# First mixer split by token tile: tile 0 ahead of the first expert gather, tile 1 beside it

## The edit

The heads' phase computes tile 0 alone. What tile 1 needs of it (keys, values, its queries, gates, decay) is kept in buffers that outlive the phase, and the first half of tile 1's output gate is made at that phase's end. Tile 1's heads, output gate, output product, norm and queries come in the phase of the search, behind tile 0's search, with rows of pass 0 between VectorE's steps. Tile 0's search goes by quarters (2 heads, 32 rows) where it went by halves, and VectorE starts on rows after the second quarter. The first 14 weights use six slots, three of which lie in the row slots; the first gathers wait for the query weights in them to be read. The weights of the output product stay in their slots until tile 1 has used them.

```diff
+        early_slot = {"a_gate": 0, "a_q": 1, "a_k": 2, "a_v0": 3, "a_v1": 4, "a_og0": 5, "a_og1": 0, "keys0": 4, "a_out0": 1,
+                      "a_out1": 2, "peer_q0_0": 3, "peer_q0_1": 5, "peer_q0_2": 4, "peer_q0_3": 5}
...
-            slot_no.append(n % RING if not last_gather else (n - last_gather[0] + RING) % (RING + MORE))
+            if n < len(early_slot):
+                slot_no.append(early_slot[key])
+            elif not last_gather:
+                slot_no.append((n - len(early_slot)) % RING)
...
         # issue_gathers
                     for c in range(PICKS):
-                        if table == "u" and c == PICKS // 2:
-                            pool.wait_ge(picks_ready, 2 * (TT * l + tt) + 2)
+                        if table == "u" and c % (PICKS // pieces_of(n)) == 0:
+                            pool.wait_ge(picks_ready, picked(n) + c // (PICKS // pieces_of(n)) + 1)
+                        if n == 0 and c in (0, 4, 8):
+                            pool.wait_ge(*released[place[("peer_q0_0", "peer_q0_2", "peer_q0_3")[c // 4]]])
                         issue(n, c)
+        def pieces_of(n):
+            return 4 if n == 0 else 2
...
         # mlstm, TensorE: heads of tile 0 alone, one piece of its output gate in each
-                        mul(b[:, 0:T], sh, NM, True, True).then_inc(bank_ready(f"w{h}"), 1)
-                        output_gate(GATE_PIECES[i][0])
+                        mul(b[:, 0:P], sel[:, h * P:(h + 1) * P], NM[:, 0:P], True, True).then_inc(bank_ready(f"w{h}"), 1)
...
+                        output_gate_part(0, i // 4, i % 4)
...
                 pe_keys(PE, "0")
+                for part in range(4):
+                    output_gate_part(1, 0, part)
                 pe_turn(PE, "yt", Y, "y_ready", tiles=(0,))
...
         # second_heads, VectorE (new)
+                for i in range(MH + 1):
+                    gather_some(2)
+                    if i < MH:
+                        h = i
...
+                        V.scalar_tensor_tensor(PT[h % 2][:, :], result(f"s{h}")[:, 0:T], MQK ** -0.5, WT[h % 2][:, :], ALU.mult, ALU.mult).then_inc(bank_free(f"s{h}"), 1)
+                    if i >= 1:
+                        h = i - 1
+                        V.wait_ge(bank_free(f"n{h}"), turn(f"n{h}"))
+                        V.bn_stats(BST[:, h % 2, :], y1(h)).then_inc(*tick("dve_step"))
+                        gather_some(1)
+                        V.wait_ge(*now("dve_step"))
+                        V.bn_aggr(MV1[:, h, :], BST[:, h % 2, :]).then_inc(*tick("dve_step"))
...
+                V.wait_ge(*nth("second_normed", MH))
+                V.tensor_tensor(Y[:, 1, :], Y[:, 1, :], OG1[:, :], ALU.mult).then_inc(*tick("second_ready"))
+                gather_some(1)
+                V.wait_ge(*now("second_ready"))
...
         # picks
                 for g in range(4):
-                    if g == 2 and early:
-                        pick_half(tt, 0)
-                        dve_residual_half(1, 1)
-                        dve_first_norm(1)
...
-                    if early and g == 2:
+                    if early:
+                        pick_piece(tt, g)
+                    if early and g == 1:
                         V.wait_ge(*nth("x_copied", 2))
                         gather_begin(0)
...
         # dve_first_norm
-                dve_token_norm(tt, f"a_ln{tt}")
+                dve_token_norm(tt, f"a_ln{tt}", beside=tt)
...
         # peer_route, TensorE
-                    pe_turn(PE, "yt", Y, None, tiles=(1,))
                     pe_vector("g00", "a_ln0g")
                     pe_vector("b00", "a_ln0b")
...
-                    second_out(0)
+                    for part in range(4):
+                        output_gate_part(1, 1, part)
...
-                    if l == 0 and e == 1:
-                        second_out(1)
-                        pe_vector("g00", "a_ln1g")
-                        pe_vector("b00", "a_ln1b")
                 for tt in tiles[1:]:
+                    second_on_tensor()
+                    pe.wait_ge(*nth("second_ready", 1))
+                    pe_turn(PE, "yt", Y, None, tiles=(1,))
...
+                    for cb in range(2):
+                        pe_rows(PE, slot_of(f"a_out{cb}"), f"o{cb}1", XT, 1, 0, 512)
+                        weight_read(f"a_out{cb}", f"o{cb}1")
+                    pe_vector("g00", "a_ln1g")
+                    pe_vector("b00", "a_ln1b")
                     for i in range(2):
                         pe.wait_ge(bank_free(f"a_ln{tt}b{i}"), turn(f"a_ln{tt}b{i}"))
                     pe_turn(PE, "xt", X, None, tiles=(tt,))
...
         # peer_route, VectorE
                     dve_first_norm(0)
-                    dve_residual_half(1, 0)
                 gather_some(10)
                 picks(tiles[0])
+                if l == 0:
+                    second_on_vector()
+                    dve_residual_half(1, 0)
+                    dve_residual_half(1, 1)
+                    dve_first_norm(1)
```

More of the change, by code:

```diff
@@ L545, in _ @@
                         sp.wait_ge(*released[before[-1]])
-                    elif n >= RING:
+                    if before and n >= last_gather[0] > before[-1] and slot_no[n] >= RING:
                         sp.wait_ge(row_used, dve_used(len(passes) - 1))
@@ L582, in act_keys, with mlstm_kept @@
                 copy(A, KEYT[:, 4 * g:4 * g + 4, :], b[:, :].rearrange("p (k n) -> p k n", k=4)).then_inc(bank_free(f"kt{g}"), 1)
[L584 to L590, removed]
+        def mlstm_kept(st):
+            return {
+                "KT": sb("KT", [P, MH // 2, T], F32, st), "VA": sb("VA", [P, TT, MH, MV + 1], F32, st),
+                "QT1": sb("QT1", [P, MH // 2, P], F32, st), "NM": sb("NM", [MH, T], F32, st),
+                "GTS": sb("GTS", [P, TT, MH], F32, st), "EMS": sb("EMS", [P, TT, MH], F32, st),
+                "OG1": sb("OG1", [P, D], F32, st), "WT": [sb(f"WT{i}", [P, T], F32, st) for i in range(2)],
+                "PT": [sb(f"PT{i}", [P, T], F32, st) for i in range(2)], "DN1": sb("DN1", [P, MH], F32, st),
+                "MV1": sb("MV1", [P, MH, 2], F32, st), "BST1": sb("BST1", [P, 2, 6], F32, st),
+                "VR1": sb("VR1", [P, 4, MH], F32, st),
+            }
@@ new lines, in output_gate_part @@
+        def output_gate_part(tt, cb, part):
+            name, w = f"og{cb}{tt}", slot_of(f"a_og{cb}")
+            if part == 0:
+                job(name, hold=True)
+                if turn(name) > 1:
+                    PE.wait_ge(bank_free(name), turn(name) - 1)
+            for k in range(2 * part, 2 * part + 2):
+                last = mul(result(name)[:, :], XT[:, k, tt * P:(tt + 1) * P], w[:, k, :], k == 0, k == KD - 1)
+            if part == 3:
+                held.discard(jobs[name][0])
+                last.then_inc(bank_ready(name), 1)
+                if tt == 1:
+                    weight_read(f"a_og{cb}", name)
@@ L591, in mlstm @@
+        def mlstm(block, st, KEYT, kept):
+            KT, VA, QT1, NM, GTS, EMS, OG1, WT, PT = (kept[k] for k in ("KT", "VA", "QT1", "NM", "GTS", "EMS", "OG1", "WT", "PT"))
+            NM = NM[:, :]
+            QT0 = sb("QT0", [P, MH // 2, P], F32, st)
+            OG0 = sb("OG0", [P, D], F32, st)
+            GA = sb("GA", [MH, 7, T], F32, st)
+            IG, GF, LN, CUM, GM, MM, NMT = (GA[:, i, :] for i in range(7))
             ONE8 = sb("ONE8", [MH, T], F32, st)
             GTOK = sb("GTOK", [P, TT, 2 * MH], F32, st)
-            GTS = sb("GTS", [P, TT, MH], F32, st)
@@ L594, in mlstm @@
[L594 to L601, removed]
+            DN = sb("DN", [P, MH], F32, st)
+            BST = sb("BST", [P, 6], F32, st)
@@ L602, in mlstm @@
+            MV2 = sb("MV2", [P, MH, 2], F32, st)
+            VR = sb("VR", [P, MH], F32, st)
+            NMR = sb("NMR", [P, MH], F32, st)
             sel = con("sel", MH)
-            GATE_PIECES = [((0, 1), (2, 3))] + [((2 * h + 2,), (2 * h + 3,)) for h in range(1, 7)] + [((), ())] * 2
-            GATE_TAKEN = {1: ("og00",), 2: ("og01",), 4: ("og10",), 6: ("og11",)}
             @block.tensor
@@ L644, in _ @@
                     weight_read(f"a_v{cb}", f"v{cb}1")
[L646 to L663, removed]
                 pe.wait_ge(S("first_in"), 32)
@@ L727, in _ @@
                 logsig_steps(LN, "gate")
[L728 to L732, removed]
+                for i in range(2):
+                    A.wait_ge(bank_ready(f"q{i}"), turn(f"q{i}"))
+                    b = pair(result(f"q{i}"))
+                    copy(A, QT0[:, 2 * i:2 * i + 2, :], b[:, :, 0:P]).then_inc(*tick("act_step"))
+                    copy(A, QT1[:, 2 * i:2 * i + 2, :], b[:, :, P:T]).then_inc(bank_free(f"q{i}"), 1)
+                for i in range(2):
+                    A.wait_ge(bank_ready(f"k{i}"), turn(f"k{i}"))
+                    copy(A, KT[:, 2 * i:2 * i + 2, :], pair(result(f"k{i}"))).then_inc(bank_free(f"k{i}"), 1)
                 for cb in range(2):
@@ L745, in normalise @@
```

(187 more changed lines are left out.)

94 lines of the change are left out of this document (39 added, 55 removed).

## The computation

```python
def mlstm_mixer(x, w_in, b_if, hn_g, w_out):
    proj = x @ w_in                      # q, k, v, two gates per head, output gate og
    ...                                  # 8 causal heads with decay, normalised per head
    out = jax.nn.sigmoid(og.astype(jnp.float32)) * hn.reshape(B, S, H * ML_V_DIM)
    return out.astype(x.dtype) @ w_out

def peer_ffn(x, w_q, sub_keys, u, v):
    q = (xt @ w_q).reshape(T, PEER_HEADS, 2, PEER_HALF)
    s = jnp.einsum('thcd,hcnd->thcn', q, sub_keys).astype(jnp.float32)
    s1, i1 = lax.top_k(s[:, :, 0], K)    # K = 16 of 128 keys, twice, for 8 heads
    s2, i2 = lax.top_k(s[:, :, 1], K)
    ...
    top_s, top_pos = lax.top_k(cand_s, K)
    expert_idx = jnp.take_along_axis(cand_i, top_pos, axis=-1)    # 128 rows for each token
    ...
        ub = jnp.take(u, eb, axis=0)
        act = jax.nn.gelu(jnp.einsum('thkd,td->thk', ub, xb), approximate=False)
        vb = jnp.take(v, eb, axis=0)
        return jnp.einsum('thk,thkd->td', gb * act, vb)

for i in range(DEPTH):
    x = layer_norm(DN_ALPHA * x + mix, ln_g[i, 0], ln_b[i, 0])
    x = layer_norm(DN_ALPHA * x + peer_ffn(x, ...), ln_g[i, 1], ln_b[i, 1])
    x = x + jax.nn.sigmoid(x @ ple_w_gate[i]) * (p[i] @ ple_w_proj[i])
```

## Baseline

| | before |
|---|---|
| median of 3 runs (lowest, highest) | 2291.57 us (2284.99, 2295.58) |
| the profiled execution: time, span | 2288.53 us, 2286.7 us |
| DMA, mean over the span | 333 GB/s |
| VectorE busy (share of the span) | 1449.2 us (63%) |
| TensorE matmul busy (share) | 1536.5 us (67%) |
| GpSimd busy (share) | 988.7 us (43%) |
| one row of a u pass on VectorE (line 969), 512 of them | mean 1217 ns |
| one row of a v pass on VectorE (line 973), 316 of them | mean 1286 ns |
| one matmul instruction of 512 columns of a streamed weight (line 288), 928 of them | 403.4 us busy in all, mean 593 ns |

### Its profile

The page is one execution under the profiler, slowest core; times in us unless marked ns, Lnnn a source line. Parts: engine busy times, 40 slices in busy tenths (PEclk is TensorE's granted clock), DMA queues, the critical chain, the costliest instruction groups (busy, mean ns, idle before and its releaser), DMA issues. The chain is left out here.

```text
span 2286.7 us, 17110 instructions
## 1 busy us (share of the span) xinstructions
PE 1536.5 (67%) x5266; PEld 885.0 (39%) x5266; DVE 1449.2 (63%) x3161; ACT 323.4 (14%) x777; POOL 988.7 (43%) x1059
## 2 busy tenths in 40 slices
PE   8987500477647458873772987745657656789997
PEld 6456500223225236321541652344433222465453
DVE  1236998778668854778788368887888676243101
ACT  1220100111111110110211011111320000133101
POOL 0102466667645555666455556653455442000000
PEclk9988855788766679886765999777668778798998
DMA  7436999999999999999999999999989999673671
GB/s 257 103 123 246 400 409 382 341 361 381 373 388 384 404 387 367 370 361 391 400 400 386 358 366 371 356 400 391 359 318 401 399 398 399 244 249 131 239 276 55
DMA packets 268532, 761.67 MB, mean 333 GB/s; under 512 B 21310, under 2 KB 46605, under 8 KB 267802
## 3 DMA queue, kind: packets, MB, share of 16 engines
q0 software_dynamic: 147456, 536.94, 61.2%
q1 hardware_dynamic: 120986, 223.64, 27.7%
HBM read 757.88 MB, written 2.62 MB: 333 GB/s over the span
## 5 line engine op out<-in xcount | busy, mean ns | idle before, releaser
L924 POOL DMA_INDIRECT ROWS<-in_peer_u,IDX x512 | 484.3, 946 | 460.5 <-DVE ROWS L969 265.2
L924 POOL DMA_INDIRECT ROWS<-in_peer_v,IDX x512 | 490.0, 957 | 355.0 <-PE bank L288 119.1
L969 DVE SCALAR_TENSOR_TENSOR ROWS<-ROWS,XP 128x1024 f32<-128x1024 f32 x512 | 601.7, 1217 | 34.5 <-issue 20.5
L973 DVE SCALAR_TENSOR_TENSOR XP<-ROWS,GATE,XP 128x1024 f32<-128x1024 f32 x316 | 406.3, 1286 | 164.0 <-DMA ROWS<-in_peer_v,IDX 153.5
L288 PE MATMUL bank<-ROWS,DG 128*128 128x512 f32 x774 | 377.8, 646 | 97.2 <-DMA ROWS<-in_peer_v,IDX 64.3
L288 PE MATMUL bank<-ring,XT 128*128 128x512 f32 (+6 forms) x928 | 403.4, 593 | 58.2 <-DMA ring<-in_ffn_w_up 30.5
L288 PEld LDWEIGHTS bank<-ring,XT 128*128 128x128 f32 x928 | 188.2, 213 | 253.4 <-issue 187.4
L288 PEld LDWEIGHTS bank<-ROWS,DG 128*128 128x128 f32 x774 | 157.3, 209 | 310.9 <-issue 214.3
L288 PE MATMUL bank<-XT,ring 128*128 128x128 f32 (+2 forms) x1504 | 210.2, 301 | 48.9 <-issue 21.6
L288 PEld LDWEIGHTS bank<-XT,ring 128*128 128x128 f32 (+1 forms) x1504 | 197.0, 203 | 65.5 <-issue 30.9
L371 POOL TENSOR_TENSOR stat<-stat,CN 128x1 f32<-128x1 f32 x6 | 3.3, 550 | 338.9 <-DVE stat L1827 136.2
(11 more groups left out here) (385 smaller groups left out, 1458.9 us busy)
## 6 DMA issues: line engine op xcount, KB each, us to landing
ring<-in_peer_w_q SPq DMA_DIRECT2D x16, 2048.0 KB
ring<-in_ple_w_gate SPq DMA_DIRECT2D x10, 2048.0 KB
ring<-in_ffn_w_gate SPq DMA_DIRECT2D x8, 2048.0 KB
ring<-in_ffn_w_up SPq DMA_DIRECT2D x7, 2048.0 KB
ring<-in_a_w_in SPq DMA_DIRECT2D x6, 2048.0 KB
ring<-in_w_in SPq DMA_DIRECT2D x6, 2048.0 KB
ring<-in_ffn_w_down SPq DMA_DIRECT2D x6, 2048.0 KB
ROWS<-in_peer_u,IDX POOLq DMA_INDIRECT x512
```

The costliest lines, as they stand in the source:

```text
L924: G.indirect_dma_start(ROWBUF[slot(n, c)][:, :], None, tables[table], bass.IndirectOffsetOnAxis(IDX[:, tt, c:c + 1], axis=0)).then_inc(row ...
L969: V.scalar_tensor_tensor(row, row, 1.0, XP[:, :], ALU.mult, ALU.mult, accum_out=ACTV[:, tt, c:c + 1]).then_inc(row_used, 1)
L973: V.scalar_tensor_tensor(XP[:, :], row, gate, XP[:, :], ALU.mult, ALU.add).then_inc(row_used, 1)
```

## Timing with the edit

The kernel now needs 1.3% more time.

The kernel after takes 2316.08 us (median of 8 runs, 2311.9 to 2321.8), the kernel before 2286.94 us beside it (8 runs): ratio 1.0126, 95% interval 1.0108 to 1.0143. That is 29 us slower. The profiled execution, with a span of 2322.7 us, took 2324.5 us, a little more than any of the eight.

The account below looks back on a forecast made before the run. VectorE and DMA both nearly full in pass 0, later passes bound by DMA: -38 + 9 + 27 + 53, less some 12 us idle and 11 us won back, about +28 us; predicted 2320 us, range 2282 to 2350.

Parts of the forecast that it names:

- Two waits of 53 us: Pass 0, VectorE without row work: about 17 us for tile 1's turn and output product, some 36 us at the phase's end.
- Pass 0's delay is carried to the end: Later passes are bound by DMA and carry pass 0's delay, about +28 us, to the end.
- 11 us as won back where DMA isn't full: Sum for pass 0: 11 us of the delay regained where DMA is not full.
- The gathers start 41 us earlier, the row work 38: Start of pass 0: first gather near 166 us instead of 207, VectorE's row work near 181 instead of 219.
- The search, 16 us: Tile 0's index search before the first gather: a quarter takes 9.5 us and needs one score group less, 16 us saved.
- The heads were to give 19 us: Heads before the first gather: about 6 us each, 3.5 us with tile 0 alone, 19 us saved in all.
- The step of 6 us: Between tile 0's norm and its queries: tile 1's product no longer stands there, 6 us saved.
- The added work of 36 us: VectorE in pass 0: 9 us of search plus some 27 us of tile 1's heads, gates and norm.
- the 27 us for tile 1's heads, gates and norm: VectorE in pass 0: tile 1's moved heads, gates and norm add some 27 us.
- the 9 us for the search: VectorE in pass 0: search work moved into it adds 9 us.
- -12: Pass 0: some 12 us of idle time that VectorE had there is taken off the sum.
- The way to the other side: Pass 0: rows between tile 1's steps cover the waits, half the 41 us is kept, 2270 us; over 0.5% faster: 0.17.

## Looking back

### Why the prediction was right

It said 2320 us, slower, because VectorE would stand still twice in pass 0, the first pass of gathers. The kernel took 2316.08 us against 2286.94 before.

**The main cause** is that moving tile 1's chain behind tile 0's search put two stretches into pass 0 in which VectorE has no row to work on: 17.7 us for the turn and output product of tile 1 and 34.6 us at the phase's end for its four query products. Pass 0 uses its rows on VectorE, only twelve row slots run ahead, and DMA fell from 409 to 276 GB/s in the stretch from 290 to 365 us. With 31 of 32 terms of these query products left out the kernel took 2295.3 us, and with rows put into the wait for the output product as well 2284.2 us, where the unchanged one took 2317.0 us and the kernel before 2286.8 us in the same runs. The second of these kernels still has 22.7 us of the two waits, of 51.1 us in the unchanged one's trace: taking 28 us of waits away removed 32.9 us, as much as the whole loss. Rows put into the wait for the output product alone, with nothing left out, made the two waits 13 us shorter and pass 0 end 14.8 us earlier.

**Two waits of 53 us.** Right: 52.3 us, 17 forecast and 17.7 measured, 36 forecast and 34.6 measured. The larger was priced from the same product in the trace of before (three query products in 21.68 us; four took 30.68 us).

**Pass 0's delay is carried to the end.** Right: pass 1 began 27.5 us later, the last pass 29.6 us later, the kernel ended 29 us later. The prediction also counted 11 us as won back where DMA isn't full, and that term was wrong: pass 0 itself moved 311 GB/s where it had moved 396, and behind it the three stretches from pass 1 to the last pass took 394.3, 422.8 and 469.7 us for 394.6, 423.0 and 467.2 us before, at a DMA share of 0.97 to 1.00 that leaves next to nothing to catch up with. The Trainium skill, on the page "DMA: Bandwidth & Descriptors", section Specifications, gives a core some 358 GB/s of HBM as a limit, half of what a stack has for its two cores, and 435 GB/s as the ceiling of the fabric; the trace, 396 GB/s over pass 0 before with one core at work, is over the first and under the second, so the first isn't the limit here.

**The gathers start 41 us earlier, the row work 38.** Wrong in size: 27.9 and 28.0 us (the forecast counted the row work from 219 us, where the first row of before starts at 222.64). It had three terms. The search, 16 us, held: from the first scores to the first indices it took 30.5 us and now takes 15.3. The heads were to give 19 us. They became far shorter, 3.2 us each instead of 6.0, and tile 0's Y was ready some 25 us earlier; but TensorE waited until 111.8 us, 4 us past that, for sub-keys whose load is issued at 77.0 us, hardly earlier than before (78.1). Turning the keys and half of tile 1's output gate, 8.02 us, stand ahead of the turn of Y as well, so that the turned Y came only 10.5 us earlier (124.2 for 134.7 us). The step of 6 us that was to come from taking tile 1's product out from between tile 0's norm and its queries gave nothing by itself: the other half of the output gate was put into that place, 16 matmul instructions in 8.83 us, as long as the product that it replaced (8.83 us). From the turned Y to the first scores the chain took 39.2 us for 41.4. What was put into that place could have been read from the diff.

**The added work of 36 us.** Too high: VectorE was busy 17.4 us longer from its first row of pass 0 to its first row of pass 1. Of the 27 us for tile 1's heads, gates and norm 15.6 were measured, of the 9 us for the search 6.9, and the rows themselves took 5.1 us less. (Each stretch of time is counted once here, for the step that began first, since VectorE's steps overlap a little: rows of 1.22 us follow one another in 1.14 us when none has to wait, and 1.28 us apart in much of the old pass 0.)

So the sum came out as -28.1 us of start, +17.4 of work, +52.3 of waits, and -14.0 of other idle time: +27.5 us. The forecast had -38, +36, +53 and -12, less 11 won back, +28. The cause and its size were right. That the total agreed to a few us is luck: the start was 10 us and the regained time 11 us too favourable, the work 19 us too dear, and these errors cancel.

**The way to the other side** was that rows beside tile 1's steps would cover the waits, for 2270 us. In the heads and gates they did: VectorE was busy 58.31 of 60 us from 230 to 290 us. The steps that wait for a whole product on TensorE had no rows beside them.

### What to carry to other kernels

When a chain is moved beside a stream that another engine must keep fed, list the points of the chain at which that engine waits for a whole product or for a phase to end, and price each by the product's row in the trace; rows between the small steps don't cover those. An earlier start of a stream is worth at most the idle time that its fullest engines have in it: in the kernel before, 15.6 us of earlier gathers, from searching in quarters alone, gave 3 us, with VectorE busy 171 of 198 us and DMA at 396 GB/s there. Before counting on the time that a shortened stage frees, look at what else its successor waits for (here the load of the sub-keys, for which TensorE stood 11 us, 4 of them after the heads were done) and at what the change itself puts into the freed place.

### What the runs showed of the hardware that was not expected

Filling the 34.6 us wait at the phase's end with 28 rows back to back gained next to nothing (2317.7 us, ratio 1.0111), because TensorE slowed down beside them: from 369 to 398 us, with the gathers at 408 GB/s, it started 16 matmul instructions of the second query product, spaced by steps of 0.7 us up to 2.8 us, though the weight that they read had landed by 353 us. ScalarE took the first of the four products only at 398.75 us, 40 us after its start, where it took it 9 us after its start without these rows. The slot of that product's weight was loaded again only then, too. TensorE went on at the usual pace within a microsecond of the gathers running dry, 9 us after VectorE's last row. In the kernel before, the same kind of product ran at full pace (192 instructions in 21.68 us) beside 396 GB/s in which the loads of weights had a share. What TensorE waited for in the slow stretch the trace doesn't name ("issue"), and it was not tried; so the cause of this slowdown is open. The Trainium skill says on the page "Runtime: NRT & Kernel Launch", section Instruction fetch mechanics, that each engine's instructions come in blocks by a DMA queue of their own, mostly hidden; whether such a fetch was late here no run shows.
